# Fewer warming products, an earlier first square root, an on-chip identity and finer waits in the opening of a hybrid encoder layer

### What is the reference?

```python
x = layer_norm(x, ln_in_g, ln_in_b)                      # 512 tokens x 1024
h = x @ w_in[l]                                          # 2048 columns, split among four mixers
y_a = pool_mixer(a, pool_lin, pool_scale)
y_b = chunk_relpos_attention(bq, bk, bv, rel_bias)       # own chunk + 8 previous chunks
y_c = swa_sink_attention(cq, ck, cv, sinks)
y_d = spatial_gating(gelu(du), gelu(dv), sgu_ln_g, sgu_ln_b, sgu_w, sgu_b)
mix = concatenate([y_a, y_b, y_c, y_d]) @ w_out
x = layer_norm(ALPHA * x + mix, ln1_g, ln1_b)
ffn = peer_ffn(x, w_q, sub_keys, expert_u, expert_v)     # per token: 8 heads x 16 of 16384 experts
x = layer_norm(ALPHA * x + ffn, ln2_g, ln2_b)
```

### What was edited?

The identity leaves the early load, and GpSimd makes it in a tile of its own (ones, then a select along the diagonal). TensorE runs 8 products of zeros and not 16, and waits for that identity and not for the early load before the first transposes. ScalarE takes block 0's square root before it copies the three spread rows out. In V, the wait for the second half of a transposed block stands ahead of the fifth of the eight products and not ahead of the first.

```diff
-EARLY = (("ident", P), ("ln_in_gT", DC), ...
+EARLY = (("ln_in_gT", DC), ...
-WARM_MATMULS, WARM_COLUMNS = 16, 128
+WARM_MATMULS, WARM_COLUMNS = 8, 128
+        ident = sb("ident", [P, P])[:, :]
-        ident = early[:, EARLY_AT["ident"]]
                 pe.wait_ge(w_loaded[weights], 16)
-                for half in range(2):
-                    evacuated(pe, ("xT", tb, half))
                 for c in range(DC):
+                    if c % 4 == 0:
+                        evacuated(pe, ("xT", tb, c // 4))
                     last = nc.tensor.matmul(ps[:, 0:width], ...
-            pe.wait_ge(early_loaded, 16)
+            pe.wait_ge(ident_set, 1)
             transposed_x(0)
             nc.scalar.activation(std[:, LN_2, 0:1], eps[:, :], ACT.Sqrt)
+            ln_std(LN_IN)
             evac(("rows", 0), ln1_sb[:, 0, :], bank(("rows", 0)))
             evac(("rows", 1), ln1_sb[:, 1, :], bank(("rows", 1)))
             evac(("rows", 2), sgu_ln_sb, bank(("rows", 2)).rearrange("p (i n) -> p i n", i=2))
-            ln_std(LN_IN)
             ln_std(LN_IN + 1)
             nc.gpsimd.memset(eps[:, :], EPS).then_inc(eps_set, 1)
-            pool.wait_ge(early_loaded, 16)
+            nc.gpsimd.memset(ident, 1.0).then_inc(ident_filled, 1)
+            pool.wait_ge(ident_filled, 1)
+            nc.gpsimd.affine_select(out=ident, in_=ident, pattern=[[-1, P]], compare_op=ALU.is_equal, fill=0.0, base=0,
+                                    channel_multiplier=1).then_inc(ident_set, 1)
+            pool.wait_ge(ident_set, 1)
```

More of the change, by code:

```diff
@@ L59 @@
 FAR_CHUNKS = REL_FAR // CHUNK
-EARLY = (("ident", P), ("ln_in_gT", DC), ("ln_in_bT", DC), ("pool_scale", 2), ("sinks", 2), ("pool_lin", 2 * DH),
+EARLY = (("ln_in_gT", DC), ("ln_in_bT", DC), ("pool_scale", 2), ("sinks", 2), ("pool_lin", 2 * DH),
          ("sgu_b", 2 * CHUNK), ("iota", TOPK))
@@ L271, in layer_program @@
         keys_loaded = sem("keys_loaded")
+        ident_filled = sem("ident_filled")
+        ident_set = sem("ident_set")
         ident2_set = sem("ident2_set")
@@ L1176 @@
     chunks = a["x"].reshape(CORES, CHUNK, D)
-    early = {"ident": np.eye(P), "iota": np.tile(np.arange(TOPK), (P, 1)),
+    early = {"iota": np.tile(np.arange(TOPK), (P, 1)),
              "ln_in_gT": a["ln_in_g"].reshape(DC, P).T, "ln_in_bT": a["ln_in_b"].reshape(DC, P).T,
```

### What did one profiled run look like?

The page is one execution under the profiler, slowest core; times in us unless marked ns, Lnnn a source line. Parts: engine busy times, 40 slices in busy tenths (PEclk is TensorE's granted clock), DMA queues, the critical chain, the costliest instruction groups (busy, mean ns, idle before and its releaser), DMA issues.

```text
span 314.1 us, 3201 instructions; the slowest of 8 cores (308.4 to 314.1 us)
## 1 busy us (share of the span) xinstructions
PE 213.5 (68%) x1169; PEld 118.2 (38%) x1169; DVE 172.3 (55%) x444; ACT 51.8 (17%) x147; POOL 86.3 (27%) x87
## 2 busy tenths in 40 slices
PE   8699999999897387645705644623645656567862
PEld 8388448586754233212202212201212222224541
DVE  2583000740374398864698754598854555555543
ACT  1443000660120331100211100012100000000020
POOL 0101200400006203864212844220844332315000
PEclk9679999999999655985556967555975555555887
DMA  7999999970854999999999999999999999999941
GB/s 199 306 346 323 365 313 330 322 276 0 231 173 141 288 327 324 311 327 321 341 343 334 339 334 344 329 343 336 339 311 328 340 337 333 338 332 335 331 156 33
DMA packets 12135, 92.49 MB, mean 294 GB/s; under 512 B 1364, under 2 KB 1492, under 8 KB 2776
## 3 DMA queue, kind: packets, MB, share of 16 engines
q0 software_dynamic: 9504, 67.11, 63.9%
q1 hardware_dynamic: 2388, 24.82, 24.5%
q10 hardware_dynamic: 228, 0.36, 0.4%
HBM read 92.03 MB, written 0.26 MB: 294 GB/s over the span
## 4 chain that ended last, share of the span: by engine, by line
PE 32%; DMA 31%; DVE 17%; POOL 7%; issue 7%; another core or an unknown queue 3%; ACT 1%; POOLq 1%; DVEq 0%
DMA w_place<-in_experts,expert 31%; POOL w_place L1088 7%; PE psum L405 7%; PE psum L627 6%; PE psum L412 6%; PE psum L542 2%; PE psum L418 2%; PE psum L454 2%; DVE o_place L921 1%; PE psum L395 1%; PE psum L586 1%; DVE o_place L944 1%; DVE o_place L946 1%; DVE key_of L947 1%
## 5 line engine op out<-in xcount | busy, mean ns | idle before, releaser
L627 PE MATMUL psum<-w_place,diag 128*64 128x256 f32 x512 | 102.6, 545 | 80.5 <-DVE diag L996 76.6
L1088 POOL DMA_INDIRECT w_place<-in_experts,expert x66 | 78.4, 1188 | 148.8 <-PE psum L627 106.8
L986 DVE SCALAR_TENSOR_TENSOR o_place<-w_place,x 128x1024 f32<-128x1024 f32 x64 | 78.2, 1223 | 44.8 <-DMA w_place<-in_experts,expert 44.7
L627 PEld LDWEIGHTS psum<-w_place,diag 128*64 128x64 f32 x512 | 42.2, 186 | 138.6 <-DVE diag L996 114.7
L743 ACT ACTIVATE active<-hidden 128x1 f32<-128x1 f32 x64 | 13.0, 203 | 151.9 <-DVE o_place L986 150.4
L996 DVE TENSOR_SCALAR diag<-ident,active,gate 128x64 f32<-128x64 f32 x64 | 27.9, 435 | 17.5 <-ACT active L743 16.9
L405 PE MATMUL psum<-w_place,x_place 128*128 128x256 f32 (+1 forms) x80 | 21.2, 423 | 0.0
L412 PE MATMUL psum<-x_place,w_place 128*128 128x128 f32 (+1 forms) x80 | 19.7, 403 | 0.0
L405 PEld LDWEIGHTS psum<-w_place,x_place 128*128 128x128 f32 x80 | 16.0, 205 | 4.1 <-issue 0.2
L586 PE MATMUL psum<-q_place,o_place 128*64 128x256 f32 x128 | 14.3, 380 | 0.4 <-ACT o_place L655 0.4
L412 PEld LDWEIGHTS psum<-x_place,w_place 128*128 128x128 f32 x80 | 11.4, 191 | 7.3 <-issue 7.3
(11 more groups left out here) (153 smaller groups left out, 180.5 us busy)
## 6 DMA issues: line engine op xcount, KB each, us to landing
q_place<-in_wq SPq DMA_DIRECT2D x4, 2048.0 KB, 47.2
o_place<-in_w_out SPq DMA_DIRECT2D x1, 4096.0 KB, 45.2
w_place<-in_w_in SPq DMA_DIRECT2D x1, 3072.0 KB, 25.2
w_place<-in_w_in SPq DMA_DIRECT2D x2, 1536.0 KB, 31.6
q_place<-in_x_rolled SPq DMA_DIRECT2D x4, 512.0 KB, 9.0
w_place<-in_w_in SPq DMA_DIRECT2D x2, 1024.0 KB, 13.0
w_place<-in_experts,expert POOLq DMA_INDIRECT x66, 20.3
x_place<-in_keys SPq DMA_DIRECT2D x1, 1024.0 KB, 6.0
```

The source lines that it names most:

```text
L627: last = nc.tensor.matmul(y_halves[CHUNK * half:CHUNK * (half + 1), i, :], diag[:, s % DIAGS, :], ring[:, s % RING, at:at + 256], start=Fa ...
L986: nc.vector.scalar_tensor_tensor(out=products[:, s % 2, :], in0=ring[:, s % RING, 0:D], scalar=1.0, in1=x1[:, :], op0=ALU.mult, op1=ALU.mu ...
L1088: return nc.gpsimd.indirect_dma_start(out=out, out_offset=None, in_=experts, element_offset=first, in_offset=bass.IndirectOffsetOnAxis(ap= ...
```

### How fast was the old version?

| what | before |
|---|---|
| time, median of 3 runs | 315.8 us |
| profiled execution, span of the slowest core (core 3) | 314.1 us |
| spans of the 8 cores in it | 308.4 to 314.1 us |
| busy PE / DVE / ACT / POOL | 213.5 / 172.3 / 51.8 / 86.3 us |
| DMA moved, mean rate | 92.49 MB, 294 GB/s |
| chain that ended last: PE / DMA / DVE / POOL | 32% / 31% / 17% / 7% |

### What did the forecast say?

The prediction took the opening to be bound by one chain, from zero products through rows, copies, square root and transposes to V of block 0. V near 12.7 us instead of 17.16, less 0.3 us, carried 4.2 us: 311.6 us, range 309.8 to 314.0.

### What happened to the run time?

Run time went down by 1.1%.

The changed kernel took 311.87 us (median of all four executions, which took 311.32, 311.38, 312.35 and 324.79 us) against 315.27 us for the kernel before beside it (four executions, 314.03 to 316.48 us). The ratio, without the execution of 324.79 us, is 0.989, 95% interval 0.985 to 0.993. The profiled execution has a span of 309.6 us on its slowest core, again core 3, against 314.1 us before.

What follows compares the result with a forecast made beforehand.

Steps and rivals of the forecast that it cites:

- the root: In the opening on ScalarE: block 0's square root can start near 6.4 us instead of 10.99, 4.6 us earlier.
- the 8 products: Opening, TensorE: removing 8 of 16 zero products takes off 3.14 us; rows done near 7.4 us, transposes from 7.9.
- block 1: Opening, ScalarE: block 1's square root, after its own statistics and the three row copies, also comes 4.5 us earlier.
- identity and V waits: Opening: transposes near 7.9 us if GpSimd has the identity; finer V waits worth little, TensorE still transposing block 1.
- The carry to the end: From V through the routing to the gathers: the opening's saving travels on, 4.2 us carried to the end.
- The 0.3 us that I took off for late data: Opening: V weights and early constants may arrive late and hold back V and the first copies; 0.3 us deducted.
- The forecast that the clock falls to half before the transposes and is back behind them: Opening: clock at half before the transposes, back at the end of the stretch to 20 us; same pattern, earlier.
- The way to no gain that I named: V of blocks 0 to 2: clock stays at half, two later V lose 6.9 us, first about 2; about 320.5 us.

### Why was the prediction right, and where its sum was off?

**The main cause.** The kernel became 1.1% faster (311.87 against 315.27 us) because ScalarE takes the square root of block 0, the first 128 tokens, before it copies the three spread rows. With that one move made in the kernel before, the products that form K began at 27.43 us on core 3, against 27.46 us with the whole change and 30.66 us before, and the mean span of the four cores of an undisturbed die fell from 308.8 to 305.7 us on one chip and to 304.8 us on another. Over all undisturbed cores in the traces, K began at 26.5 us on the mean with that move alone (10 cores), at 26.5 with the whole change (12 cores) and at 29.6 before (8 cores). With that one move taken out of the change, the time was that of the kernel before beside it (311.5 us, ratio 1.0004, interval 0.996 to 1.005).

**Right: the root.** I forecast that block 0's square root would start near 6.4 us and not at 10.99; it started at 6.48.

**Off: the 8 products.** The prediction took 3.14 us from TensorE for 8 products, the rows done near 7.4 us, the first transposes near 7.9 and V near 12.7. On core 3 the products became 2.50 us shorter (6.28 to 3.78) and the row passes 2.26 us longer (3.15 to 5.41). The rows were done at 10.31 us, the first transposes began there, and V began at 14.20. With 16 products put back into the changed kernel, the rows ended at 10.52 us. The step that failed was to hold the row passes at 0.43 us each when the work ahead of them was halved; the term for the products was worth 0.2 us on core 3 and not about 3.

**Off: block 1.** The prediction had block 1's square root 4.5 us earlier as well. It came 2.0 to 3.3 us earlier on the eight cores: on core 3 at 10.84 us against 13.79, held by the third copy of the slow rows. On the four cores whose row passes stayed near 0.43 us the rows were done at 7.4 to 7.8 us, as forecast, but there the square root waited for block 1's statistics, and TensorE stood idle 0.78 to 2.21 us ahead of block 1's transposes. Against the same cores before, K moved by 2.5 to 3.7 us on those four cores and by 3.2 to 3.7 us on the four with slow row passes. So the products' term was not earned where the passes kept their rate either.

What the earlier root really saved on core 3 was TensorE's idle time: 2.01 us ahead of the first transposes and 0.78 us ahead of the second, which the timeline of before shows and that of after does not.

```profile
12.46 1.94 PE L395 MATMUL psum<-early,q_place 128*128 128x128 f32 x8 [2.01 <-DVE q_place L801]
15.19 1.97 PE L395 MATMUL psum<-early,q_place 128*128 128x128 f32 x8 [0.78 <-DVE q_place L801]
```

With 0.16 us from the shorter run up to the rows' end and 0.24 us from a quicker V of block 0 (4.84 to 4.60) this makes the 3.2 us by which K moved.

**What the row passes tell of TensorE's rate.** In the kernel before, the windows of core 3 count the passes of the zero products in one microsecond each (stretch, busy PE with count, granted clock, DMA share, GB/s):

```profile
3.00:4.00 1.00, 1.00 (x7) 1.00 0.85 307
...
6.00:7.00 1.00, 1.00 (x10) 1.00 0.86 217
```

A pass that reaches into two stretches counts in both. The mean pass of the zero products took 421 ns between 3 and 4 us and 275 ns between 6.5 and 7.2 us, and the rows began at 7.25 us, after that rise. On core 0 of the same execution the mean pass took 421 ns between 3 and 4 us and 275 ns already between 5 and 6 us (9 passes between 4 and 5 us, 11 in the next). With 8 products the rows began at 4.53 to 4.83 us on the eight cores: on cores 2 to 5 all six passes took 0.85 us (5.48 us together), on the others nearly all took 0.43 (2.84 to 3.01 us). Which cores are slow changes from run to run (1, 2, 5, 6 and 7 with the square root put back). Over all traces, 15 of 24 cores had slow rows behind 8 products (5.48 or 5.49 us, the other nine 2.84 to 3.01) and none of 40 behind 16 (2.84 to 3.37 us).

The granted clock reads 1.00 over row passes of 0.85 us on core 3 and of 0.43 us on core 0, so it does not tell the two apart. What speaks for a lower clock is that the transposes and V passes on core 3 that follow the slow rows took as long as those on core 0 at a granted clock of 0.50 (3.96 us for sixteen transposes against 1.97 for eight, 634 ns for the mean V pass against 628). That the row passes were slow for the same reason is an inference of mine and was not shown. On core 3 TensorE was busy 0.98 us or more of every microsecond from 2 to 18 us, through zero products, rows, transposes and V of block 0, and yet its V passes grew short only within that V: 634 ns between 14 and 16 us, 418 ns between 16 and 18, 379 ns behind that. What sets the moment at which the rate goes up, no run shows.

**Nearly free: identity and V waits.** V of block 0 could not use a finer wait: on core 3 VectorE's copy of the second half ended at 13.70 us (12.33 + 1.37), and V began at 13.99 in the timeline, when the transposes of block 1 were through. The prediction had this right. The identity was there at 1.39 us (1.10 + 0.29), but in the kernel before with only the square root moved and the identity still loaded, the first transposes began at 10.46 us on core 3 against 10.31. On five of the 16 cores in the two traces of that kernel TensorE did stand idle for that load, for 0.21 to 1.05 us; on the three of them that were undisturbed K began at 26.2 to 26.5 us, against 26.5 us on the mean with the whole change.

**The carry to the end.** What the prediction said of the way from V to the gathers held: the chain is TensorE's, the first gather moved by the 3.20 us that K moved, and the ratio of the times gives 3.5 us. I had forecast 4.2 us. What came is the part of the early square root, since K stood as early with that move alone; what the shorter products were to add did not come, and V of block 0 began at 14.20 us on core 3 and not near 12.7. The 0.3 us that I took off for late data was not needed there: V began as soon as block 1's transposes were through. The profiled executions differ by 4.5 us, more than the opening gave; the interval of the ratio (2.3 to 4.8 us of 315.27) holds both, and why this pair differs by more was not looked into. The forecast that the clock falls to half before the transposes and is back behind them, only earlier, held on core 0 (0.50 from 9 to 15 us, against 12 to 17 before) and not on core 3, where the column reads 1.00 in every window up to 27 us, also over the transposes at the slow rate. The way to no gain that I named, a clock that stays low through V of blocks 0 to 2, did not come: V of blocks 1 and 2 took 3.46 us each, as before.

### What carries over to other kernels?

When an engine runs a list in program order, look for the small operation that the critical chain waits for behind copies nobody needs yet: here one 0.29 us square root stood 4.7 us behind its input, and moving it was worth the whole gain. The duration of work that only fills TensorE ahead of other work need not be what cutting it gives: here 8 products less took 2.50 us from core 3, and its row passes grew by 2.26. Before cutting such work, ask how long the next products take without it (0.85 us a row pass against 0.43, on 15 of 24 cores), and look at every core, since the slowest one is the time. A part that frees an engine helps only as far as the next thing in that engine's list can start: core 0's TensorE, with fast rows, stood idle for 2.13 us.

### What was not expected of the hardware?

At the same point of the program, 4.5 to 4.8 us after the start, six row passes took 2.84 to 3.01 us on four cores and 5.48 us on the other four, in one execution of one program. The granted clock read 1.00 on core 3, one of the slow ones, in every window from the start to 27 us, over sixteen transposes in 3.96 us and over eight in 1.04. And the faster rows did not bring those cores much ahead: core 0, with rows in 2.99 us, began V at 12.84 us and core 3 at 13.99, since core 0's TensorE then stood idle for 2.13 us ahead of block 1's transposes, which took 1.97 us on both cores, with a granted clock of 0.50 on core 0 and of 1.00 on core 3. VectorE had begun block 1's statistics there only at 8.12 us, after 0.58 us of waiting for x.
